# Expert layer of a two-block network: gathered rows as the loaded operand over split up weights

## The chip, the cores and the metric

One Trainium2 chip, one core. The metric is the device time of one execution in microseconds, as the median of several runs. The whole network runs in one program, and the change touches its last stage only.

## The reference, cut to what matters

The network has two blocks over a sequence of 512 tokens with 1024 features, in float32. The last step is a layer of 32 experts; each token goes to two of them.

```python
def hier_moe(h, w_rg, b_rg, w_re, b_re, w_up, w_down):      # h (512, 1024)
    ...
    combine = jnp.sum(jax.nn.one_hot(expert_id, N_EXPERTS) * w2[..., None], axis=1)
    out = jnp.zeros_like(h)
    for n in range(N_EXPERTS):                               # 32
        a, b = jnp.split(h @ w_up[n], 2, axis=-1)            # w_up[n] (1024, 512)
        out = out + combine[:, n:n + 1] * ((jax.nn.silu(a) * b) @ w_down[n])   # w_down[n] (256, 1024)
    return out
```

## The kernel before

`moe` (L4217 on) runs four program blocks one after the other: `route` (logits and the choice of experts), `place` (which token stands in which slot), `experts` and `combine`. The change is in `experts`, with its buffers in `moe`.

**Blocks of rows.** Slots are grouped in blocks of 96 rows (`ROWS`), each of one expert. 32 blocks run here, one per expert; the code provides for up to 42. Steps 0 and 1 are written out, the middle ones stand in a loop of pairs (`each_block`), the last two are written out again. A buffer has two sides and block n uses side n mod 2. Tiles of 128 features are numbered c (8 of them, `KD`); the expert's hidden width is 256, so the up product has 512 columns.

**What happens to one block.**
- POOL gathers its 96 rows of 4 KB from the normalised rows in HBM (L4010, an indirect DMA).
- PE turns them into columns: eight transposes into PSUM (`turn_rows`, L4024); DVE copies them to `expert_x` in two copies of 384 (`columns`, L4119).
- PE makes the up product (`first`, L4035): 4 groups of 128 outputs x 8 tiles, the up weights loaded as the left operand (128x128), 96 columns moved, in plain f32. Each such matmul shows as two instructions in the profile, 64 in all. The result stands feature by row, so the hidden values need no turning.
- ACT makes the silu (L4071), DVE multiplies (`gated`, L4127), ACT casts the product to fp32r (L4086) and DVE takes the rest (`split_hidden`).
- PE makes the down product (`second`) as three fp32r products (`product`, L384 to L386: high x high, high x low, low x high), 12 matmuls with 96 columns loaded and 512 moved. The down weights were split before: ACT casts (L4079), DVE subtracts (`split`, through `rest`, L379).
- ACT copies the result to `expert_y` (L4097), SP stores it.

**The order, written out by hand.** All engines work strictly through their lists and are tied by counting semaphores.
- PE, step n: `first(n+1)`, `turn_rows(n+2)`, `second(n)`.
- ACT, step n: silu and hidden cast of n+1, result copy of n, cast of the down weights of n+1.
- DVE, step n: gate and hidden rest of n+1, columns of n+2, rest of the down weights of n+1.
- SP, step n: load the down weights of n+1 (L3973) once an older set is split, load the up weights of n+2 (L3970) once the up product of n is done, store block n-1 (L3980). The up weights of the first two experts are loaded in `route` (`first_experts`, L4260).

```python
                if inside(n, 2):
                    expert = expert_of(later(n, 2))
                    sp.wait_ge(e.up_done, at_block(n, 1, 1))
                    load_up(later(n, 2), expert)
```

The up weights are loaded with partition p holding row p of each of the eight tiles, so each piece is one row of 512 values, 2 KB; rows of the down weights are 4 KB. Both rings of two up loads (2 MB each) are `k.ring`.

Of the kernel before, what the change touches and what calls it, by code (L numbers as in the profile page):

```python
# [19 lines left out]
F32R = mybir.dt.float32r  # L20
U32 = mybir.dt.uint32
I32 = mybir.dt.int32
ALU = mybir.AluOpType
# [3769 lines left out]
FTE = EF // P  # L3793

# [122 lines left out]
def experts(k, r, rows_dram, y_dram, up, dn, e):  # L3917
# [4 lines left out]
    wu = A["w_up_2"][0].rearrange("e (t p) n -> e p t n", p=P)  # L3922
    wd = A["w_down_2"][0].rearrange("e (t p) n -> e p t n", p=P)

    XB, UB, YB = 0, 2, 4
# [8 lines left out]
    def pair(n, per):  # L3934

        return n[0] * per + (n[1] // 2 + 1) * per if isinstance(n, tuple) else (n // 2 + 1) * per

# [22 lines left out]

    with nc.Block(no_gpsimd_drain=True) as block:
        @block.sync
        def _(sp):
# [5 lines left out]
            def load_up(n, expert):  # L3969
                sp.dma_start(up[side(n)], wu[bass.ds(expert, 1)].rearrange("o p t n -> p (o t) n")).then_inc(e.up_loaded[side(n)], 16)  # L3970
# [26 lines left out]
            each_block(sp, before, step)  # L3997
            store((before, 3, 4))
# [18 lines left out]
        def _(pe):  # L4017
            def turn_rows(n):
# [291 lines left out]
```

## Time and profile before

| what | value |
|---|---|
| median of 3 runs | 2733.13 us (2729.95 to 2734.3) |
| span of the profiled execution | 2731.6 us |
| mean granted clock of TensorE over the span | 0.973 of full |
| busy in the span: PE, DVE, ACT, POOL | 2544.9, 1481.8, 1020.1, 226.4 us |
| expert stage, first cast to end of the last down product | 2345.2 to 2703.0 us |
| up loads in the stage | 30 of 2048 KB, median 11.4 us from issue to landing (the page counts 32, with the two in `route`) |

The profiled execution's own time is its span: 2731.6 us from the first to the last instruction, 1.5 us below the median of the runs. Times inside the trace count from the start of the span. Busy times of different engines overlap. PE is the matmul stream, PEld the loading of the left operand, which runs beside it. A matmul's duration in a row holds its pipeline latency, so what one costs in a stream is the distance between starts.

### The profile page before, as it was taken

Reading aid. Unit: us, or ns where it says so; the run is one execution under the profiler, and the core shown is the slowest. Engines: PE = TensorE matmul, PEld = TensorE weight load, DVE = VectorE, ACT = ScalarE, POOL = GpSimd, SP = SyncE. Lnnn points to the kernel's source line nnn. Section 1 sums busy time; section 2 is a strip of 40 time slices with the busy share of each in tenths; the row PEclk is TensorE's granted clock in tenths of the full one; section 3 lists DMA queues with packets and bytes.
Section 4 is the critical chain, followed back from the end, with each engine's and each line's share of the span. In section 5 each row is a group of like instructions: output and inputs, shape, how many; then the busy total and the mean of one; then the engine's idle time right before and its main releaser. Section 6 shows DMA issues by size and latency. Waiting matters only on the chain. (4 is left out here: it accounts for less than half of the span.)

```text
span 2731.6 us, 34315 instructions
## 1 busy us (share of the span) xinstructions
PE 2544.9 (93%) x12689; PEld 2032.0 (74%) x12689; DVE 1481.8 (54%) x2251; ACT 1020.1 (37%) x1706; POOL 226.4 (8%) x260
## 2 busy tenths in 40 slices
PE   6999997789999999999999999999898988799995
PEld 5777786667888885766788887687586767699994
DVE  5766445654555534744555544477897564433333
ACT  3423342334544425423444433433334522133331
POOL 0000001000000000000000000555141000111111
PEclk9999999999999999999999999999999998799997
DMA  4122231032333321112333422222021013699995
GB/s 144 70 85 93 93 108 51 28 139 77 92 92 96 137 93 63 62 62 78 93 92 100 127 96 93 95 82 93 32 86 38 31 71 108 226 372 375 371 375 200
DMA packets 212513, 329.04 MB, mean 120 GB/s; under 512 B 13873, under 2 KB 110033, under 8 KB 212401
## 3 DMA queue, kind: packets, MB, share of 16 engines
q1 hardware_dynamic: 206784, 310.43, 33.1%
q0 software_dynamic: 4736, 16.78, 2.0%
q8 instruction: 70, 1.15, 0.2%
q10 hardware_dynamic: 881, 0.34, 0.0%
q14 instruction: 42, 0.34, 0.0%
HBM read 298.43 MB, written 29.10 MB: 120 GB/s over the span
## 5 line engine op out<-in xcount | busy, mean ns | idle before, releaser
L384 PE MATMUL ps<-ffn_parts 128*128 128x512 f32 x1056 | 411.6, 390 | 2.5 <-DVE ffn_parts L379 1.7
L386 PE MATMUL ps<-ffn_parts 128*128 128x512 f32 x1056 | 410.9, 389 | 0.0
L385 PE MATMUL ps<-ffn_parts 128*128 128x512 f32 x1056 | 410.8, 389 | 0.0
L4035 PEld LDWEIGHTS ps<-expert_x,ring 128*128 128x128 f32 x2048 | 235.0, 193 | 8.1 <-DVE expert_x L4119 3.3
L4035 PE MATMUL ps<-expert_x,ring 128*128 128x96 f32 x2048 | 234.9, 276 | 3.8 <-DVE expert_x L4119 3.0
L384 PEld LDWEIGHTS ps<-ffn_parts 128*128 128x128 f32 x1056 | 198.2, 188 | 46.5 <-issue 2.6
L386 PEld LDWEIGHTS ps<-ffn_parts 128*128 128x128 f32 x1056 | 198.2, 188 | 41.4
L385 PEld LDWEIGHTS ps<-ffn_parts 128*128 128x128 f32 x1056 | 198.2, 188 | 40.8
L379 DVE TENSOR_TENSOR ffn_parts<-ring,ffn_parts 128x1024 fp32r<-128x1024 f32 x132 | 157.7, 1223 | 117.9 <-ACT ffn_parts L2334 107.4
L379 POOL TENSOR_TENSOR w_lo<-ring,w_hi 128x512 fp32r<-128x512 f32 (+1 forms) x112 | 160.0, 1433 | 720.9 <-ACT w_hi L543 720.6
L2385 DVE SCALAR_TENSOR_TENSOR y_tmp<-ps,pcol,y_tmp 128x511 f32<-128x511 f32 x88 | 61.9, 745 | 214.0 <-ACT y_tmp L2318 214.0
L379 DVE TENSOR_TENSOR front_w_lo<-ring,front_w_hi 128x512 fp32r<-128x512 f32 x104 | 71.5, 688 | 138.6 <-ACT front_w_hi L925 138.4
L925 ACT CAST front_w_hi<-ring 128x512 fp32r<-128x512 f32 x104 | 63.9, 618 | 219.8 <-PE ps L386 219.7
L301 PE MATMUL ps<-brow,ident 128*128 128x512 f32 x238 | 119.1, 641 | 22.6 <-PEq L1827 6.1
L543 ACT CAST w_hi<-ring 128x512 fp32r<-128x512 f32 (+1 forms) x112 | 68.2, 610 | 185.4 <-PE ps L386 178.0
L379 DVE TENSOR_TENSOR expert_down_lo<-moe_down,expert_down_hi 128x1024 fp32r<-128x1024 f32 x64 | 75.5, 1222 | 96.4 <-ACT expert_down_hi L4079 96.4
L3331 DVE SCALAR_TENSOR_TENSOR conv_gate<-conv_u,pcol,conv_gate 128x512 f32<-128x512 f32 x120 | 114.2, 999 | 1.8
L384 PE MATMUL ps<-kept_hi,w_hi 128*128 128x512 f32 x256 | 101.5, 396 | 3.7 <-POOL w_lo L379 2.5
L2318 ACT ACTIVATE y_tmp<-ps,pcol 128x512 f32<-128x512 f32 x88 | 63.7, 774 | 109.7 <-PE ps L386 109.5
L384 PE MATMUL ps<-front_h_hi,front_w_hi 128*128 128x512 f32 (+1 forms) x232 | 97.5, 420 | 4.4 <-ACT hst L1256 2.7
L301 PEld LDWEIGHTS ps<-brow,ident 128*128 128x128 f32 x238 | 46.2, 205 | 74.5 <-issue 73.9
L384 PE MATMUL ps<-wo_hi,lhs_hi 128*128 128x512 f32 x256 | 100.5, 393 | 0.4 <-DVE lhs_lo L379 0.4
(636 smaller groups left out, 5210.1 us busy)
## 6 DMA issues: line engine op xcount, KB each, us to landing
ring<-in_w_up SPq DMA_DIRECT2D x32, 2048.0 KB, 11.4
ring<-in_ffn_w_up SPq DMA_DIRECT2D x88, 512.0 KB, 4.9
moe_down<-in_w_down SPq DMA_DIRECT2D x32, 1024.0 KB
ring<-in_ab_w_in SPq DMA_DIRECT2D x13, 2048.0 KB, 7.7
ring<-in_w_in SPq DMA_DIRECT2D x11, 2048.0 KB, 7.9
ring<-in_ffn_w_down SPq DMA_DIRECT2D x10, 2048.0 KB, 7.7
ring<-in_c_w_in SPq DMA_DIRECT2D x6, 2048.0 KB, 8.0
expert_results<-expert_y SPq DMA_DIRECT2D x32, 384.0 KB, 7.7
```

The source lines that it names most:

```text
L301: k.nc.tensor.matmul(k.ps[:, bank, :], k.ident[:, :], k.brow[:, 0:BANK], start=True, stop=True)
L379: return engine.tensor_tensor(lo, whole, hi.bitcast(F32), ALU.subtract)
L384: nc.tensor.matmul(out, left[0], right[0], start=start, stop=False, **more)
L385: nc.tensor.matmul(out, left[0], right[1], start=False, stop=False, **more)
L386: return nc.tensor.matmul(out, left[1], right[0], start=False, stop=stop, **more)
L543: nc.scalar.copy(part(w_hi, p), chunk(j)[:, rows, cols]).then_inc(k.w_hi_ready.sem, 1)
L925: k.nc.scalar.copy(self.part(0, p), self.raw(p)).then_inc(k.w_hi_ready.sem, 1)
L2318: last = nc.scalar.activation(ybuf[:, s, half, :], bank(s, half), ACT.Identity, bias=column(bias, i, s, half), scale=column(tap1, i, s, half))
L2385: nc.vector.scalar_tensor_tensor(out=ybuf[:, s, half, 1:T], in0=bank(s, half)[:, 0:T - 1], scalar=column(tap0, i, s, half), in1=ybuf[:, s, ...
L3331: nc.vector.scalar_tensor_tensor(out=y[:, j, :], in0=u[:, j, i:i + T], scalar=tap[:, n:n + 1], in1=y[:, j, :], op0=ALU.mult, op1=ALU.add)
L4035: last = nc.tensor.matmul(k.ps[:, UB + s, m * ROWS:(m + 1) * ROWS], up[s][:, c, m * P:(m + 1) * P], e.x[:, s, c, :], start=(c == 0), stop= ...
```

## The change

- The roles of the up product's operands are exchanged: the 96 columns of the gathered rows are loaded, and the 512 columns of the up weights are moved. The result stands row by feature (96x512, one PSUM bank).
- Six of the eight feature tiles are multiplied as three fp32r products, so ACT and DVE split the up weights (`split_up`, three pairs of tiles per block, 128x1024 each, one buffer for all blocks) and the columns (`split_x` on ACT, `columns` on DVE). The last two tiles (`WHOLE`) stay in f32 and need no splitting.
- Partition p now holds rows 2p and 2p+1 of each pair of tiles, so a piece of an up load is two rows, 4 KB. The load is parted in two DMAs: the six split tiles first (signal `up_loaded`), the two whole ones later (`whole_loaded`). The transposes of the rows read every second feature to match.
- The hidden rows have to be turned: `turn_hidden`, two transposes, after `second(n)`.
- The order of each engine is new. SP waits for the splitting of n (not its product) to issue the first part of n+2, stores n-2, and issues the rest and the down weights of n+2. ACT and DVE begin their step with the down weights.
- Buffers: `expert_rows` and `expert_y` use `y_tmp`, silu, hidden and zeros use `h_cm`, to make room for the split up weights.

```diff
+WHOLE = 2
+SPLITS = (KD - WHOLE) // 2
...
+def up_rows(w):
+
+    return w.rearrange("e (t p b) n -> e p t (b n)", p=P, b=2)
...
+    wu = up_rows(A["w_up_2"][0])
...
+            def load_up(n, expert, tiles, signal):
+                sp.dma_start(up_runs(up[side(n)])[:, tiles, :], wu[bass.ds(expert, 1)].rearrange("o p t n -> p (o t) n")[:, tiles, :]).then_inc(signal[side(n)], 16)
...
             def step(n):
-                if inside(n, -1) and inside(n, 1):
-                    expert = expert_of(later(n, 1))
-                    sp.wait_ge(e.down_split, at_block(n))
-                    load_down(later(n, 1), expert)
-                if inside(n, 2):
+                more = inside(n, 2)
+                if more:
                     expert = expert_of(later(n, 2))
-                    sp.wait_ge(e.up_done, at_block(n, 1, 1))
-                    load_up(later(n, 2), expert)
-                if inside(n, -1):
-                    store(later(n, -1))
+                    sp.wait_ge(e.up_split, at_block(n, SPLITS, SPLITS))
+                    load_up(later(n, 2), expert, SPLIT_ROWS, e.up_loaded)
+                if inside(n, -2):
+                    store(later(n, -2))
+                if more:
+                    sp.wait_ge(e.whole_done, at_block(n, 1, 1))
+                    load_up(later(n, 2), expert, WHOLE_ROWS, e.whole_loaded)
+                    sp.wait_ge(e.down_split, at_block(n, 1, 1))
+                    load_down(later(n, 2), expert)
...
+            store((before, 2, 4))
...
-                    last = nc.tensor.transpose(k.ps[:, XB + c // NT, (c % NT) * ROWS:(c % NT + 1) * ROWS], e.rows[0:ROWS, s, c * P:(c + 1) * P], k.ident[0:ROWS, 0:ROWS])
+                    features = e.rows[0:ROWS, s, (c // 2) * 2 * P:(c // 2 + 1) * 2 * P].rearrange("r (p b) -> r b p", b=2)[:, c % 2, :]
+                    last = nc.tensor.transpose(k.ps[:, XB + c // NT, (c % NT) * ROWS:(c % NT + 1) * ROWS], features, k.ident[0:ROWS, 0:ROWS])
...
+                out = k.ps[0:ROWS, UB + s, :]
                 pe.wait_ge(e.x_ready, at_block(n, 1, 1))
-                pe.wait_ge(e.up_loaded[s], pair(n, 16))
+                pe.wait_ge(e.whole_loaded[s], pair(n, 16))
                 if not early(n, 2):
                     pe.wait_ge(e.hidden, at_block(n, 1, -1))
-                for m in range(2 * FTE):
-                    for c in range(KD):
-                        last = nc.tensor.matmul(k.ps[:, UB + s, m * ROWS:(m + 1) * ROWS], up[s][:, c, m * P:(m + 1) * P], e.x[:, s, c, :],
-                                                start=(c == 0), stop=(c == KD - 1), skip_group_check=True)
-                last.then_inc(e.up_done, 1)
+                for c in range(WHOLE):
+                    last = nc.tensor.matmul(out, e.x_whole[:, s, c, :], up[s][:, KD - WHOLE + c, :], start=(c == 0), stop=False)
+                last.then_inc(e.whole_done, 1)
+                for q in range(SPLITS):
+                    pe.wait_ge(e.up_split, at_block(n, SPLITS, q + 1))
+                    for c in (2 * q, 2 * q + 1):
+                        last = product(nc, out, [x[:, s, c, :] for x in (e.x_hi, e.x_lo)], [w[:, c, :] for w in (e.up_hi, e.up_lo)], False, c == 2 * SPLITS - 1)
+                    last.then_inc(e.up_done, 1)
...
+            def turn_hidden(n):
+                s = side(n)
+                pe.wait_ge(e.hidden, at_block(n, 1, 1))
+                if not early(n, 1):
+                    pe.wait_ge(e.hid_split, at_block(n))
+                for j in range(FTE):
+                    last = nc.tensor.transpose(turned_hidden()[:, j * ROWS:(j + 1) * ROWS], e.hid[0:ROWS, s, j * P:(j + 1) * P], k.ident[0:ROWS, 0:ROWS])
+                last.then_inc(e.hid_turned, 1)
...
+                if inside(n, 1):
+                    turn_hidden(later(n, 1))
...
+            def split_up(n, q):
+                s = side(n)
+                if q == 0:
+                    act.wait_ge(e.up_loaded[s], pair(n, 16))
+                if not early(n, 1):
+                    act.wait_ge(e.up_done, at_block(n, SPLITS, q + 1 - SPLITS))
+                nc.scalar.copy(e.up_hi[:, 2 * q:2 * q + 2, :], up[s][:, 2 * q:2 * q + 2, :]).then_inc(e.up_cast, 1)
+
+            def split_x(n):
+                s = side(n)
+                act.wait_ge(e.turned, at_block(n, 1, 1))
+                if not early(n, 2):
+                    act.wait_ge(e.up_done, at_block(n, SPLITS, -SPLITS))
+                for first, end in X_SPLIT:
+                    last = nc.scalar.copy(e.x_hi[:, s, first:end, :], turned_x(first, end))
+                last.then_inc(e.x_cast, 1)
...
+            def step(n):
                 if inside(n, 1):
                     split_down(later(n, 1))
-
-            def at_block_pairs(n):
-                return n[0] * 16 + 16 * (n[1] // 2) if isinstance(n, tuple) else 16 * (n // 2)
-
+                if inside(n, 2):
+                    split_up(later(n, 2), 0)
+                    split_up(later(n, 2), 1)
+                if inside(n, 1):
+                    silu(later(n, 1))
+                if inside(n, 2):
+                    split_x(later(n, 2))
+                    split_up(later(n, 2), 2)
+                result(n)
+                if inside(n, 1):
+                    split_hidden(later(n, 1))
+
...
+            def split_up(n, q):
+                s = side(n)
+                dve.wait_ge(e.up_cast, at_block(n, SPLITS, q + 1))
+                rest(nc.vector, e.up_lo[:, 2 * q:2 * q + 2, :], up[s][:, 2 * q:2 * q + 2, :], e.up_hi[:, 2 * q:2 * q + 2, :]).then_inc(e.up_split, 1)
...
-                    dve.wait_ge(e.up_done, at_block(n, 1, -1))
-                for half in range(2):
-                    c = slice(half * NT, (half + 1) * NT)
-                    last = nc.vector.tensor_copy(e.x[:, s, c, :], k.ps[:, XB + half, 0:NT * ROWS].rearrange("p (c m) -> p c m", c=NT))
+                    dve.wait_ge(e.up_done, at_block(n, SPLITS, -SPLITS))
+                dve.wait_ge(e.x_cast, at_block(n, 1, 1))
+                nc.vector.tensor_copy(e.x_whole[:, s, :, :], turned_x(KD - WHOLE, KD))
+                for first, end in X_SPLIT:
+                    last = rest(nc.vector, e.x_lo[:, s, first:end, :], turned_x(first, end), e.x_hi[:, s, first:end, :])
                 last.then_inc(e.x_ready, 1)
...
             def step(n):
                 if inside(n, 1):
+                    split_down(later(n, 1))
+                if inside(n, 2):
+                    split_up(later(n, 2), 0)
+                    split_up(later(n, 2), 1)
+                if inside(n, 1):
                     gated(later(n, 1))
-                    split_hidden(later(n, 1))
                 if inside(n, 2):
                     columns(later(n, 2))
+                    split_up(later(n, 2), 2)
                 if inside(n, 1):
-                    split(later(n, 1))
-
+                    split_hidden(later(n, 1))
...
+        e.rows, e.y = (k.ytmp[:, 2 * n:2 * n + 2, :] for n in range(2))
+        e.x_hi, e.x_lo = (sb("expert_x_" + name, [P, 2, KD - WHOLE, ROWS], F32R, c) for name in ("hi", "lo"))
+        e.x_whole = sb("expert_x_whole", [P, 2, WHOLE, ROWS], to=c)
+        e.up_hi, e.up_lo = (sb("expert_up_" + name, [P, KD - WHOLE, BANK], F32R, c) for name in ("hi", "lo"))
...
-                sp.dma_start(up[n], A["w_up_2"][0][n].rearrange("(t p) n -> p t n", p=P)).then_inc(e.up_loaded[n], 16)
+                for tiles, signal in ((SPLIT_ROWS, e.up_loaded), (WHOLE_ROWS, e.whole_loaded)):
+                    sp.dma_start(up[n].rearrange("p (t b) n -> p t (b n)", b=2)[:, tiles, :], up_rows(A["w_up_2"][0])[n][:, tiles, :]).then_inc(signal[n], 16)
```

## Rows read from the trace of the kernel before

**Rows 1.** Windows: stretch, length, busy PE, PEld, DVE, ACT, POOL, clock, DMA, GB/s.

```profile
2414.52:2520.19 105.67, 105.67 (x843) 97.44 (x842) 40.02 (x60) 36.41 (x61) 11.17 (x20) 1.00 1.04 372
2680.00:2690.00 10.00, 9.15 (x74) 8.27 (x72) 3.33 (x5) 2.96 (x4) 0.00 (x0) 1.00 0.28 95
2690.00:2703.00 13.00, 8.38 (x26) 4.97 (x25) 3.07 (x4) 3.65 (x7) 0.00 (x0) 0.74 0.10 30
```

**Rows 2.** Timeline of PE over one block, 2510 to 2524 us.

```profile
2512.73 7.28 PE L4035 MATMUL ps<-expert_x,ring 128*128 128x96 f32 x64
2519.85 0.83 PE L4024 MATMUL ps<-ident,expert_rows 96*128 96x96 f32 x8
2520.46 0.45 PE L384 MATMUL ps<-expert_down_hi,expert_hid_hi 128*96 128x512 f32 x1
...
2523.30 0.92 PE L4035 MATMUL ps<-expert_x,ring 128*128 128x96 f32 x7
```

**Rows 3.** Waits, 2330 us to the end: the longest two of PE.

```profile
PE ps L384 <- DVE expert_down_lo L379: 4.6, 1, 4.6
...
PE ps L4035 <- DVE expert_x L4119: 3.0, 2, 1.9
```

**Rows 4.** Landing of up loads issued at 2382.82, 2393.39, 2435.65, 2657.55 (line L3970).

```profile
DMA to landing us min/median/max: 12.7/12.7/12.7
...
DMA to landing us min/median/max: 12.1/12.1/12.1
...
DMA to landing us min/median/max: 11.1/11.1/11.1
...
DMA to landing us min/median/max: 10.8/10.8/10.8
```

**Rows 5.** A matmul of f32 with 512 columns: timeline at 136 us, and its line.

```profile
136.02 1.88 PE L1147 MATMUL ps<-x_tm,q_region 128*128 128x512 f32 x4
...
L1147 PE MATMUL ps<-x_tm,q_region x24: 590/592/592, 136.0 to 159.7; 128*128 128x512 f32 x24
```

**Rows 6.** Groups by line and form over the ten blocks of rows 1.

```profile
L379 DVE TENSOR_TENSOR expert_down_lo<-moe_down,expert_down_hi 128x1024 fp32r<-128x1024 f32 x20 | 23.6, 1222 | 31.1 <-ACT expert_down_hi L4079 31.1
L4079 ACT CAST expert_down_hi<-moe_down 128x1024 fp32r<-128x1024 f32 x20 | 20.0, 1052 | 0.0
...
L4097 ACT COPY expert_y<-ps 96x512 f32<-96x512 f32 x20 | 10.7, 583 | 23.9 <-PE ps L386 23.9
...
L379 DVE TENSOR_TENSOR expert_hid_lo<-expert_hid,expert_hid_hi 128x192 fp32r<-128x192 f32 x10 | 3.6, 359 | 4.2 <-ACT expert_hid_hi L4086 4.2
...
L4086 ACT CAST expert_hid_hi<-expert_hid 128x192 fp32r<-128x192 f32 x10 | 3.5, 352 | 4.2 <-DVE expert_hid L4127 4.2
```

**Rows 7.** Groups by line and form, whole span: two forms out of the stage.

```profile
L3060 ACT COPY scratch<-ps 128x384 f32<-128x384 f32 x8 | 3.8, 478 | 6.6 <-PE ps L2979 6.6
...
L379 DVE TENSOR_TENSOR kept_lo<-mem_cm,kept_hi 128x256 fp32r<-128x256 f32 x8 | 9.1, 1210 | 1.3 <-ACT kept_hi L545 1.3
```

**Rows 8.** The page, DMA issues: loads of 2 MB in rows of 2 KB and 4 KB.

```profile
ring<-in_w_in SPq DMA_DIRECT2D x11, 2048.0 KB, 7.9
ring<-in_ffn_w_down SPq DMA_DIRECT2D x10, 2048.0 KB, 7.7
```

**Rows 9.** DMA view of 2488 to 2510 us in 40 slices of 0.55 us: rates.

```profile
GB/s 399 458 380 454 380 395 391 413 406 395 395 421 346 272 264 279 279 398 417 417 425 432 410 410 380 391 350 410 402 406 402 391 283 220 287 320 402 406 439 372
```

**Rows 10.** Timeline of all engines, at the stage's start and end.

```profile
2345.15 1.99 ACT L4079 CAST expert_down_hi<-moe_down 128x1024 fp32r<-128x1024 f32 x2 [24.66 <-PEq L3801]
...
2360.74 0.40 SPq L3970 DMA_DIRECT2D ring<-in_w_up  x1
...
2694.05 2.00 ACT L4079 CAST expert_down_hi<-moe_down 128x1024 fp32r<-128x1024 f32 x2
2697.55 0.74 PE L384 MATMUL ps<-expert_down_hi,expert_hid_hi 128*96 128x512 f32 x1 [4.57 <-DVE expert_down_lo L379]
2702.36 0.59 PE L386 MATMUL ps<-expert_down_hi,expert_hid_lo 128*96 128x512 f32 x1
```

More of the change, by code:

```diff
@@ L3936, in pair, with pairs_before @@
         return n[0] * per + (n[1] // 2 + 1) * per if isinstance(n, tuple) else (n // 2 + 1) * per
+    def pairs_before(n):
+        return n[0] * 16 + 16 * (n[1] // 2) if isinstance(n, tuple) else 16 * (n // 2)
     def pair_before_last(queue):
@@ L3959, in inside, with up_runs, turned_x, turned_hidden @@
         return n[1] + d < n[2] if isinstance(n, tuple) else n + d >= 0
+    def up_runs(ap):
+        return ap.rearrange("p (t b) n -> p t (b n)", b=2)
+    def turned_x(first, last):
+        half = first // NT
+        return k.ps[:, XB + half, (first % NT) * ROWS:(last - half * NT) * ROWS].rearrange("p (c m) -> p c m", m=ROWS)
+    def turned_hidden():
+        return k.ps[:, HB, 0:FTE * ROWS]
     with nc.Block(no_gpsimd_drain=True) as block:
@@ L4065, in _, with split_hidden @@
         def _(act):
+            def split_up(n, q):
[13 more added lines that the diff above has]
+                last.then_inc(e.x_cast, 1)
             def silu(n):
                 s = side(n)
-                act.wait_ge(e.up_done, at_block(n, 1, 1))
+                act.wait_ge(e.up_done, at_block(n, SPLITS, SPLITS))
                 if not early(n, 2):
                     act.wait_ge(e.hidden, at_block(n, 1, -1))
-                nc.scalar.activation(e.silu[:, s, :], k.ps[:, UB + s, 0:FTE * ROWS], ACT.Silu).then_inc(e.silu_ready, 1)
+                nc.scalar.activation(e.silu[0:ROWS, s, :], k.ps[0:ROWS, UB + s, 0:EF], ACT.Silu).then_inc(e.silu_ready, 1)
+            def split_hidden(n):
+                s = side(n)
+                act.wait_ge(e.hid_turned, at_block(n, 1, 1))
+                if not early(n, 2):
+                    act.wait_ge(e.down_done, at_block(n, 1, -1))
+                nc.scalar.copy(e.hid_hi[:, s, :], turned_hidden()).then_inc(e.hid_cast, 1)
             def split_down(n):
@@ L4079, in split_down, with result @@
                     nc.scalar.copy(e.dn_hi[:, s, j, :], dn[s][:, j, :]).then_inc(e.down_cast, 1)
-            def split_hidden(n):
+            def result(n):
                 s = side(n)
-                act.wait_ge(e.hidden, at_block(n, 1, 1))
-                if not early(n, 2):
-                    act.wait_ge(e.down_done, at_block(n, 1, -1))
-                nc.scalar.copy(e.hid_hi[:, s, :], e.hid[:, s, :]).then_inc(e.hid_cast, 1)
-            def step(n):
-                s = side(n)
-                if inside(n, 1):
-                    silu(later(n, 1))
-                    split_hidden(later(n, 1))
                 act.wait_ge(e.down_done, at_block(n, 1, 1))
                 if not early(n, 2):
-                    act.wait_ge(e.y_stored[s], at_block_pairs(n))
+                    act.wait_ge(e.y_stored[s], pairs_before(n))
                 for half in range(2):
@@ L4241, in moe @@
+        e.up_hi, e.up_lo = (sb("expert_up_" + name, [P, KD - WHOLE, BANK], F32R, c) for name in ("hi", "lo"))
+        flat_h = k.h[:, :, :].rearrange("p c t -> p (c t)")
+        e.silu, e.hid = (flat_h[:, n * 2 * EF:(n + 1) * 2 * EF].rearrange("p (s f) -> p s f", s=2) for n in range(2))
         e.dn_hi, e.dn_lo = (sb("expert_down_" + name, [P, 2, FTE, D], F32R, c) for name in ("hi", "lo"))
         e.hid_hi, e.hid_lo = (sb("expert_hid_" + name, [P, 2, FTE * ROWS], F32R, c) for name in ("hi", "lo"))
-        e.zeros = sb("zeros", [P, D], to=c)
@@ L4248, in moe @@
         e.y_zeroed, e.y_ended = (k.new_count(name).sem for name in ("y_zeroed", "y_ended"))
-        e.turned, e.x_ready, e.up_done, e.silu_ready, e.hidden, e.down_cast, e.down_split, e.hid_cast, e.hid_split, e.down_done, e.y_ready = (
-            k.new_count(name).sem for name in ("rows_turned", "columns_ready", "up_done", "silu_ready", "hidden_ready", "down_cast", "down_split", "hidden_cast",
-                                               "hidden_split", "down_done", "y_ready"))
+        e.turned, e.x_cast, e.x_ready, e.up_cast, e.up_split, e.whole_done, e.up_done, e.silu_ready, e.hidden, e.hid_turned = (
+            k.new_count(name).sem for name in ("rows_turned", "columns_cast", "columns_ready", "up_cast", "up_split", "whole_done", "up_done", "silu_ready",
+                                               "hidden_ready", "hidden_turned"))
@@ L4252, in moe @@
+        e.down_cast, e.down_split, e.hid_cast, e.hid_split, e.down_done, e.y_ready = (
+            k.new_count(name).sem for name in ("down_cast", "down_split", "hidden_cast", "hidden_split", "down_done", "y_ready"))
         down = sb("moe_down", [P, 2, FTE, D], to=c)
```

50 lines of the change are left out of this document (29 added, 21 removed).

## The prediction

> **What bounds the kernel now.** The page shows PE busy for 93% of the span, so I went to the expert stage, the only one the change touches. By the windows view, in ten blocks (105.67 us) PE is busy for all of it, DVE for 40.0, ACT for 36.4, the DMA share is 1.04 at 372 GB/s and the clock is full [rows 1]. Two resources look full at once, so the next views had to tell which one sets the pace. The timeline of PE shows one block: the up product 7.12 us (from 2512.73 to 2519.85), eight transposes 0.61, and then the down product, 12 instructions in 2.84 (2520.46 to 2523.30), 0.237 each; from one block to the next 10.57 us [rows 2]. The waits of PE hold no DMA at all, only two short waits for columns and one of 4.6 us at the end [rows 3]. So PE sets the pace. How far is DMA behind it? The landing time of the up load tells. It is issued once per block, always at the same point of PE's work, so if it lands earlier from block to block, the queue is shrinking. Over four blocks it falls from 12.1 to 11.1 us [rows 4]: 0.25 per block, so the transfers of one block take 10.57 - 0.25 = 10.32 us. In between it jumps up again; over the whole stage, 26 blocks, it falls only from 12.7 to 10.8 us, 0.07 per block, so the jumps cost 0.18 each block on average and the mean is 10.50 [rows 4]. **DMA thus has only 0.07 to 0.25 us per block to spare.** Whatever PE saves beyond that falls to the transfers. In bytes: 2048 + 1024 KB of weights, 384 gathered, 384 stored are 3.93 MB, and 3.93 MB in 10.57 us are the 372 GB/s.
>
> **What PE saves.** Removed are 64 instructions of 114 ns (7.28/64), 7.12 us per block [rows 2]. Added: the two unsplit tiles, f32 with 512 columns, two instructions each. Rows of that form: four took 1.88 us with the last one's 0.59 in it, so (1.88 - 0.59)/3 = 0.43 apart [rows 5]; four are 1.72. Then 6 tiles x 3 products = 18 instructions of exactly the form of the down product (96 columns loaded, 512 moved), 0.237 each: 4.27. Then two transposes of the hidden rows, at 0.61/8 each, 0.15. Up is 6.0 instead of 7.1, and the block 1.72 + 4.27 + 0.61 + 2.84 + 0.15 = 9.6 instead of 10.57. The stride of two in the transposed rows stands in no row; I cost it at nothing, as the transposes' number and size stay, and at twice their time it would add 0.6 and bring PE level with the transfers, not past them.
>
> **What ACT and DVE get.** ACT adds three casts of 128x1024 (1.0 each [rows 6]), the cast of the columns out of PSUM (0.48 for 384 elements [rows 7], 0.35 for 192) and a silu that is 256 wide, not 192 (+0.05): 3.64 + 3.0 + 0.83 + 0.05 = 7.5. DVE adds three subtractions (1.18 each), turns two column copies of 384 (0.5 each) into one copy of 192 and two subtractions (about 0.35 + 0.55 + 0.36) and gates 256 wide (+0.07): 4.0 + 3.54 + 0.26 + 0.07 = 7.9 [rows 1, 6]. Both lie under 9.6. Their cover is the order of the work: the split halves of the up weights have one buffer, so pair q of block n+2 can be cast as soon as the products of pair q of block n+1 are done, and PE needs it only a block later, with over 6 us in hand. The column split is tighter: the transposes of n+2 end at 6.5 us in PE's step, ACT and DVE need 2.1 and may be 1 late by another pair, and PE wants the columns at 9.6. Nothing of this is on the path, by a margin of about half a microsecond.
>
> **What the transfers do.** Two things. First their length. An up load keeps its 2 MB but goes in runs of 4 KB, not 2. Alone, 2 MB in 2 KB rows (the mixer's input weights) land in 7.9 us and 2 MB in 4 KB rows (the FFN's down weights) in 7.7 [rows 8], so I take 0.2 off: 10.32 - 0.2 = 10.1, and with the jumps (0.18) 10.3. Against it: while rows are gathered, rates fall to 220 to 320 GB/s, in two low stretches here, one for each of two blocks [rows 9], and a run of twice the length that takes turns with a gathered row prolongs that stretch; at worst 0.4. Bounds for the block are 9.9 and 10.7; I take 10.35, near the landing rows. Second their start. Now the up load of block 2 waits for the whole up product of block 0, and goes out at 2360.74 [rows 10]. After the change SP waits only for the three split pairs of block 0: its weights are there when the stage starts at 2345.2, three casts and the last subtraction take 4.6, so it goes out at 2349.8, **11 us earlier**. SP's order (first part of up, store, last part, down) costs 0.4 per issue [rows 10], one issue more per block, which hides in the 10 us of a block. Each wait of SP (up_split, y_ready, whole_done, down_split) comes in the order in which the work ends, so nothing due stands behind a later one.
>
> **The end of the stage.** Now PE waits 4.57 us for the last down split, since ACT casts it (2.0) after the result copy of block 30, and then does the last down product at half clock, 5.4 us instead of 2.8 [rows 1, 10]. After the change that cast comes first in the step. What is late next is the split of the hidden rows, behind the result copy: 1.07 + 0.35 + 0.36 = 1.8 us [rows 6]. That is 2.8 + 2.6 = 5.4 us saved.
>
> **The sum.** Thirty blocks are loaded in the stage. Last split part of up landed: 2349.8 + 29 x 10.35 + 4.0 (1.5 of 3.93 MB) + 2.1 (what a lone 2 MB load takes beyond its bytes: 7.7 - 5.6) = 2656.1. From there: two casts and subtractions 3.4, and the column work behind them 1.8, 5.2 in all; up 6.0; down of block 30 and the hidden transposes 3.0; the wait 1.8; the last down product 2.8: 18.8, rounded up to 19 for semaphores. The end of the last product moves from 2702.95 to 2675.1: 27.8 us. All that follows (copy, store, combine) stays. The profiled span is 2731.6, 1.5 below the median of 2733.13; I take the gain off the median: 2705.3, so **2705.5**. Split up: PE alone would save 31 x 1.0 = 31 us plus the 5.4 and a shorter first block, and the transfers take back some 12. The first ten blocks or so run at PE's 9.6, since the stream began early, and then PE waits, about 0.75 us per block, for columns that stand on ACT and DVE behind a load.
>
> A rule against the sum: the row shows 372 GB/s held through the stage [rows 1]. The Trainium skill (DMA: Bandwidth & Descriptors, Where 436 GB/s comes from) puts HBM at about 358 GB/s per core. By that a block could not be shorter than 3.93 MB/358 = 11.0 us as an estimate. The trace is already below that, so the measurement decides; the page's single-core table reaches more.
>
> **The rivals.**
> - The transfers don't shorten, or the gather stretch grows (the rule above pushes the same way): 10.8 per block. Sum 2349.8 + 29 x 10.8 and so on: 13 later, 2718.5. For it: a shared queue was never seen with 4 KB runs beside the gather. Against: fewer packets, equal bytes. Chance 0.17.
> - The transfers fall to 9.8 or less once they no longer queue, and PE's 9.6 is the bound: 31 + 5.4 + 3 us at the start, about 40: 2693. For: the jumps and the 1.04 share may be crowding. Against: the drift of 0.25 is steady. Chance 0.13.
> - Slower: ACT and DVE become the bound, since the up halves have one buffer and both engines work strictly in order. Place: columns of n+2 behind two pairs of up and the gate. To cost more than is gained, the period must pass 11.25, that is 0.9 above the transfers; ACT and DVE instructions would have to take 1.36 times their rows. It would happen if DVE is slowed by its neighbour: a subtraction of 256 elements took 1210 ns where POOL worked beside it [rows 7]. Here POOL works 1.1 us per block [rows 1], so at most 1 us is at risk. At 1.4 times: 11.1 to 11.4 per block, about 2741. Chance 0.07.
> - It doesn't do what it says: the early issue is blocked or the landing of the first part waits for the old point; 11 us less, 2716. Chance 0.05.
> - A half clock in each block, from PE's new waits. A wait of 0.85 us stood in 2680 to 2690, at clock 1.00 [rows 1]; 4.57 us of it brought 0.74. I give it no chance of its own.
>
> **The numbers.** My forecast, a bound by transfers at 10.1 to 10.6, has 0.58: 2698 to 2713. The range takes in both DMA rivals in most of their width: 2692 to 2724. Below 0.2% (5.5 us, what a measurement of this kernel can tell) counts as the same: faster 0.88, same 0.04, slower 0.08.
>
> **What would show it.** Right: up matmuls of 96x512, period 9.6 in the first ten blocks and 10.2 to 10.5 later, DMA share still 1.0, GB/s about 380, first up load 11 us earlier, PE waiting below 1 us per block for columns, no half clock at the end. Wrong: DMA share below 0.95 with PE full (PE bound), ACT or DVE over 9 us busy per block, or packets of 2 KB still in the stage.

## The result, and the profile after

| | before | after |
|---|---|---|
| median of runs on the same chip (4 each) | 2732.15 us (2729.95 to 2734.3) | 2702.06 us (2700.03 to 2712.49) |
| span of the profiled execution | 2731.6 | 2701.4 |
| first cast of the stage to the end of its last product | 2345.15 to 2702.95: 357.8 | 2341.53 to 2672.5: 331.0 |
| from block to block | 10.57 | 9.74 |

The ratio is 0.9901, 95% interval 0.988 to 0.9922: 1% faster, inside the forecast range. Of the 30.2 us between the two spans, 26.8 were saved in the stage and 3.6 lie ahead of it. Those 3.6 are not the change's: 1.1 us are there already at 2295 us, where both kernels issue the same instructions, and 2.5 come from 64 router matmuls (L3710), which took 9.26 us in this execution and 11.78 in the other, since more of them ran at full clock (medians 279 and 408 ns). When the changed kernel ran again (e0_after below) its first product began at 2355.02 instead of 2350.99.

The windows view over twice ten blocks answers to [rows 1], same columns. The third row is the wait at the end:

```profile
2403.64:2501.04 97.40, 97.40 (x442) 65.92 (x441) 76.03 (x101) 73.15 (x110) 11.21 (x20) 1.00 1.03 389
2501.04:2598.44 97.40, 97.40 (x442) 65.93 (x441) 76.06 (x101) 73.14 (x110) 11.19 (x20) 1.00 1.03 404
2669.00:2674.00 5.00, 2.98 (x12) 1.86 (x12) 0.36 (x1) 1.12 (x3) 0.00 (x0) 1.00 0.27 79
```

PE is busy for all of both stretches. DVE has 7.6 us of work per block (forecast 7.9) and ACT 7.3 (7.5). A block needs 3.93 MB. In the first ten blocks the transfers move 389 GB/s, which is 3.79 MB in 9.74 us, so they fall behind by 0.14 MB per block, and what was loaded ahead covers it. In the second ten they move 404 GB/s, and that is 3.93 MB. So the engine that I expected to wait doesn't wait at all. The waits of PE agree: between 2385 and 2640 us there is none. But the lead is used up. From 2450 us on, ACT finds an up load not yet landed now and then, for 0.4 us at most (total, times, longest):

```profile
ACT expert_up_hi L4114 <- DMA ring<-in_w_up: 1.7, 6, 0.4
```

The changed kernel thus ends with PE as the bound and the transfers level with it.

PE's timeline over one block, as in [rows 2]:

```profile
2501.04 1.88 PE L4061 MATMUL ps<-ring,expert_x_whole 128*96 128x512 f32 x4
2502.36 0.80 PE L384 MATMUL ps<-expert_up_hi,expert_x_hi 128*96 128x512 f32 x1
2503.00 0.39 PE L385 MATMUL ps<-expert_up_lo,expert_x_hi 128*96 128x512 f32 x1
...
2506.93 1.08 PE L4050 MATMUL ps<-ident,y_tmp 96*128 96x96 f32 x8
2507.79 0.46 PE L384 MATMUL ps<-expert_down_hi,expert_hid_hi 128*96 128x512 f32 x1
...
2510.61 0.33 PE L4075 MATMUL ps<-ident,h_cm 96*128 96x96 f32 x2
2510.78 1.88 PE L4061 MATMUL ps<-ring,expert_x_whole 128*96 128x512 f32 x4
```

From start to start: the up product takes 5.89 (2501.04 to 2506.93), the eight transposes 0.86 (to 2507.79), the down product 2.82 (to 2510.61), the two transposes of the hidden rows 0.17: 9.74. The split products stand 0.231 apart (2503.00 to 2506.93 is 17 of them in 3.93). Against the forecast of 9.6 the transposes are the one item that grew, from 0.61 to 0.86.

The start and the end of the stage, against [rows 10], from the timeline of all engines:

```profile
2341.53 2.94 ACT L4114 CAST expert_up_hi<-ring 128x1024 fp32r<-128x1024 f32 x3 [24.66 <-PEq L3810]
...
2346.27 8.98 SPq L3992 DMA_DIRECT2D ring<-in_w_up  x2
...
2350.99 3.73 PE L4061 MATMUL ps<-ring,expert_x_whole 128*96 128x512 f32 x4 [1.99 <-DVE expert_x_lo L379]
...
2669.54 0.45 PE L384 MATMUL ps<-expert_down_hi,expert_hid_hi 128*96 128x512 f32 x1 [1.72 <-DVE expert_hid_lo L379]
...
2672.13 0.39 PE L386 MATMUL ps<-expert_down_hi,expert_hid_lo 128*96 128x512 f32 x1
```

The first up load goes out 4.7 us after the stage's first cast, where it was 15.6 (2360.74 - 2345.15): the 11 us of the forecast. At the end PE waits 1.72 us for the split of the hidden rows, as named, and the last down product keeps the full clock (1.00 in the third row of the windows). Not foreseen is the 3.73: the first four f32 products ran at half clock (0.50 from 2349.5 to 2356.3). Ahead of it PE had waited 1.21 us for the rows and then, from 2349.01, 1.99 for their columns.

Put together, the stage's 26.8 us by stretches (start of one block's up product to another's):

| stretch | before | after | saved |
|---|---|---|---|
| first cast to up product of block 0 | 8.03 | 9.46 | -1.43 |
| block 0 to block 2 | 22.19 | 23.43 | -1.24 |
| block 2 to block 31 (29 steps) | 307.44 | 284.32 | 23.12 |
| block 31 to the end | 20.14 | 13.78 | 6.36 |

The third row is 28 steps of 0.83 us each. The last step takes 11.6 us in both kernels: PE stands idle ahead of its up product, 0.85 us before and 1.70 after, with nothing named that it waits for. The fourth row holds 1.2 us for the shorter up product of block 31.

### The profile page after: what moved, and what is told of

The parts are those of the page before. It is cut to its first block and busy times, and to the rows that moved or that the text cites. A ratio compares the mean times of both kernels' runs of the same rounds, so it can differ in the third digit from the quotient of the medians.

```text
span 2701.4 us, 32454 instructions
## 1 busy us (share of the span) xinstructions
PE 2514.5 (93%) x11409; PEld 1926.1 (71%) x11409; DVE 1595.8 (59%) x2379; ACT 1137.8 (42%) x1866; POOL 228.2 (8%) x260
## 5 line engine op out<-in xcount | busy, mean ns | idle before, releaser
L379 DVE TENSOR_TENSOR expert_up_lo<-ring,expert_up_hi 128x1024 fp32r<-128x1024 f32 x96 | 116.1, 1220 | 9.2 <-ACT expert_up_hi L4114 8.9
L4114 ACT CAST expert_up_hi<-ring 128x1024 fp32r<-128x1024 f32 x96 | 101.0, 1054 | 46.1 <-PEq L3810 24.7
L385 PE MATMUL ps<-kept_lo,w_hi 128*128 128x512 f32 x256 | 101.1, 395 | 0.0
L386 PE MATMUL ps<-kept_hi,w_lo 128*128 128x512 f32 x256 | 100.9, 394 | 0.0
```

What stands on the lines that cost most here:

```text
L379: return engine.tensor_tensor(lo, whole, hi.bitcast(F32), ALU.subtract)
L385: nc.tensor.matmul(out, left[0], right[1], start=False, stop=False, **more)
L386: return nc.tensor.matmul(out, left[1], right[0], start=False, stop=stop, **more)
L4114: nc.scalar.copy(e.up_hi[:, 2 * q:2 * q + 2, :], up[s][:, 2 * q:2 * q + 2, :]).then_inc(e.up_cast, 1)
```

## The experiments

Two theories stand after the result. **A:** the transfers have ample room now, and PE is the bound at 9.74, a quarter microsecond of it from the stride of two in the transposed rows. **B:** the transfers are just under their limit, and anything that shortens PE further is taken back by them. Beside these: what is it that made the transfers faster, the 4 KB runs, the early issue, or something else? "Mean period" below is the distance of up products, over blocks 11 to 30 unless another stretch is named. Where a recorded expectation speaks of a theory A or B, it means its own.

**e1_runs_2k.** Runs of 2 KB again, hence adjacent features (the diffs show the main lines only).

```diff
-    return w.rearrange("e (t p b) n -> e p t (b n)", p=P, b=2)
+    return w.rearrange("e (t p) n -> e p t n", p=P)
-   features = e.rows[...].rearrange("r (p b) -> r b p", b=2)[:, c % 2, :]
+   features = e.rows[0:ROWS, s, c * P:(c + 1) * P]
```

> The changed kernel with the up weights again in runs of 2 KB (row p of each tile) and the transposes reading adjacent features. Theory A, the transfers ran at 9.74 us per block only because of the 4 KB runs: a block takes 10.1 to 10.4 us, PE waits 0.6 to 0.9 us per block for columns, the DMA rate stays near 380 GB/s, and the kernel takes 8 to 16 us more than the changed one (2710 to 2718). Theory B, the transfers had the room before, and only PE sets the pace: the stride of two leaves the transposes (0.86 back to 0.61), the block takes 9.5 us and the kernel about 7 us less than the changed one (2695).

Measured: 2706.64 us (2704.52 to 2710.09), ratio 0.9911 [0.9894, 0.9927]. The period is 9.50 in blocks 2 to 8, so the stride did cost a quarter microsecond. Then it grows, with steps of up to 11.1, and has a mean of 9.95. Neither expectation came true: the period lies between the two, and the time is that of the changed kernel run again (2706.27, ratio 0.9912, below). Its windows and its waits of PE from 2385 to 2640 us show PE waiting for columns:

```profile
2420.00:2500.00 80.00, 78.83 (x361) 51.68 (x360) 61.65 (x82) 56.63 (x89) 11.85 (x16) 1.00 1.04 393
2500.00:2580.00 80.00, 77.22 (x352) 50.33 (x351) 59.96 (x80) 55.98 (x88) 12.99 (x16) 1.00 1.04 392
```

```profile
PE ps L4061 <- DVE expert_x_lo L379: 3.8, 9, 0.8
ACT expert_up_hi L4114 <- DMA ring<-in_w_up: 34.4, 17, 3.4
```

The second line says where the columns were held up: ACT waited 34.4 us for up loads, against 1.7 in the changed kernel. The second stretch holds 2.78 us without a matmul: this is the course that I had forecast for the change itself (full pace at first, then waits of up to 0.8 us for columns), only at 9.95 rather than 10.35.

**e2_plain_turn.** Adjacent features alone, runs stay at 4 KB (the products then pair other features with the weights' rows, so the output is another one). It tells the stride from the run.

> The changed kernel with the transposes reading adjacent features, while the weights stay in 4 KB runs (the features of rows and weights no longer match, so this changes what is computed; only the time is read). If the stride of two is what makes eight transposes take 0.86 us and not 0.61, they take 0.61 here and, where PE sets the pace, a block takes 9.49 us instead of 9.74, 7 to 8 us in all. If the stride is not it, both stay. If the transfers are already at their limit at 9.74, the transposes shrink but the block does not.

Measured, one run: 2710.11 us; period 9.49 in the first eight blocks, mean 9.94. Its timeline has the transposes back at 0.61 (2506.41 to 2507.02):

```profile
2506.41 0.82 PE L4050 MATMUL ps<-ident,y_tmp 96*128 96x96 f32 x8
2507.02 0.45 PE L384 MATMUL ps<-expert_down_hi,expert_hid_hi 128*96 128x512 f32 x1
```

Runs of 4 KB (9.94) and of 2 KB (9.95) give the same period, so the longer run alone doesn't make these transfers faster.

**e3_short_4k and e4_short_2k.** The third product of the split (low columns by high weights) is left out, so PE has 6 x 0.23 = 1.4 us less per block; once with 4 KB runs and once with 2 KB runs and adjacent features. The transfers must then set the period.

```diff
-   last = product(nc, out, [x_hi, x_lo], [up_hi, up_lo], False, c == 2 * SPLITS - 1)
+   nc.tensor.matmul(out, e.x_hi[:, s, c, :], e.up_hi[:, c, :], start=False, stop=False)
+   last = nc.tensor.matmul(out, e.x_hi[:, s, c, :], e.up_lo[:, c, :], start=False, stop=...)
```

> The changed kernel without the third product of the up part (low columns times high weights left out for six tiles), so PE has 6 x 0.23 = 1.39 us less per block: 8.35. What the block then takes is the time of whatever comes second. If the transfers in 4 KB runs are it: 9.3 to 9.7 us per block, PE waiting about 1 us each; the 9.74 was then barely PE's. If ACT and DVE are it (7.4 and 7.7 us busy per block): near 8.4.

> As the run without the third product, but with the weights in 2 KB runs and adjacent features: the time of the transfers alone in the old runs. If the length of the runs decides the transfers' speed, 10.1 to 10.4 us per block, 0.5 or more above the 4 KB run. If it does not, the same as the 4 KB run within 0.15.

Measured, one run each: 2707.72 and 2710.46 us. The period of e3 is 8.4 to 8.5 in three early steps, then 10.17, above both of its expected values; that of e4 is 10.24, within the 0.15 of e3 that was to mean that the run's length doesn't decide. With PE 1.4 us per block shorter the kernel is no faster, and its blocks late in the stage are longer than the unshortened kernel's 9.74. e3's windows:

```profile
2420.00:2500.00 80.00, 69.06 (x296) 43.95 (x295) 58.10 (x79) 53.82 (x87) 13.04 (x16) 0.98 1.03 381
2500.00:2580.00 80.00, 70.43 (x302) 44.85 (x300) 57.20 (x76) 54.24 (x86) 15.53 (x16) 0.98 1.03 388
```

PE has 10 us free in 80 and the transfers still move only 381 to 388 GB/s, less than the 404 of the changed kernel. So B holds, in an odd form: the rate of the transfers isn't fixed. In the changed kernel it is 389 and then 404 while PE holds the blocks at 9.74 in both stretches, and it is 381 to 388 here, where PE leaves them free. Per block the transfers by themselves take 10.17 to 10.24 us, close to the 10.35 of the forecast.

**e0_after and e5_late_issue.** The changed kernel again, and the same with SP's wait for the first part of an up load put back to the point where the whole up product is done.

```diff
-   sp.wait_ge(e.up_split, at_block(n, SPLITS, SPLITS))
+   sp.wait_ge(e.up_done, at_block(n, SPLITS, SPLITS))
```

> The changed kernel once more, on the chip of this group, as the base of the others. If its 9.74 us per block is PE's own work, the profile shows 9.74 again in all blocks and the time stays near 2702. If it was a lucky meeting of transfers, single blocks of 10 us and more appear and the time goes to 2705 to 2710, near the run with 2 KB runs.

> The changed kernel with the first part of the up load of n+2 issued only when the up product of n is done, as before the change. Theory A, the early issue carries the gain (transfers near their limit, a stream begun 11 us earlier): PE waits for split pairs or columns, some 5 to 11 us more than the changed kernel. Theory B, PE sets the pace with a whole block of slack in the queue: within 3 us of the changed kernel.

Measured: e0 2706.27 (2705.09 to 2709.46), ratio 0.9912 [0.9895, 0.993], 9.74 in every step from block 2 to block 30. e5 2717.99 (2716.11 to 2722.21), ratio 0.9952 [0.9934, 0.9969]. SP's timeline, e0 and then e5:

```profile
2350.36 8.93 SPq L3992 DMA_DIRECT2D ring<-in_w_up  x2
```

```profile
2361.84 0.95 SPq L3992 DMA_DIRECT2D ring<-in_w_up  x2
```

The early issue is worth 11.7 us in the median, a little more than expected. That this is nearly the 11.5 us between the two issues is chance. In e5 every block's load is issued later, and its stage began 2.1 us earlier, so against the first up product the first load is 13.6 us later. From that product to the end of the last one the traces show 17.0 us more. The two steps after block 2 take 12.5 and 11.5 instead of 9.74, 4.5 us in all (PE waits and the first products run at half clock, 0.91 over 2380 to 2400). Blocks 4 to 30 add 9.8 (mean period 10.22 at 386 to 387 GB/s), the last step and the end 2.8. A stream without its lead makes PE wait, and then runs at the rate of e3.

**e7_gather_128.** What differs between 404 and 386? The packets do. The mean durations below come from the packet records of 2420 to 2640 us (medians are 84 ns for 2 KB of weights and 159 for 4 KB):

```
kernel     2 KB load  4 KB load/store  gathered 4 KB   GB/s
before        94 ns        160 ns          223 ns       373
after          -           166             183          399
e0_after       -           166             183          399
e1            89           162             185          393
e2             -           167             200          393
e3             -           170             208          386
e4            90           161             211          386
e5             -           169             197          389
```

Where the gather of 96 rows meets weight loads, in stretches of 2 to 4 us per block, its packets take some 200 to 250 ns, the weights' packets slow down too and the rate falls to about 290 to 340. In the changed kernel the gather meets the store of 96 rows in every second block from 2550 us on, and there its packets take 159 to 162 ns at 408 to 425 GB/s; in the blocks between they take 186 to 198. Weights go to 128 partitions, gather and store to 96. So this experiment gathers 128 rows (32 of them unused): more bytes, the same width as the weights.

```diff
-   nc.gpsimd.indirect_dma_start(e.rows[0:ROWS, s, :], ..., ap=e.slot_token[0:ROWS, s:s + 1], axis=0))
+   nc.gpsimd.indirect_dma_start(e.rows[:, s, :], ..., ap=e.slot_token[:, s:s + 1], axis=0))
```

> The changed kernel with the gather widened to 128 rows (the 32 extra ones are row 0, read by nobody), so that each of the 16 DMA engines writes the same eight partitions as in a weight load and not six. Theory P, packets of loads and gather slow each other (200 to 250 ns instead of 159) because a gather of 96 rows writes from another engine to the partitions that a load is writing: packets stay at 159 to 165 ns during the gather, its stretch runs near 410 GB/s. Theory Q, it is two queues on one engine: they are slow as before, and the stretch only gets longer with 128 rows. The time: P 0 to 2 us less than the changed kernel, since PE sets the pace there; Q 0 to 8 us more.

Measured: 2703.51 (2700.14 to 2708.11), ratio 0.9896 [0.9876, 0.9917], 9.74 from block 2 to block 30. The DMA view over 2445 to 2490 us in 40 slices, e0_after and then this one:

```profile
GB/s 422 411 411 419 360 295 324 408 419 419 411 415 426 284 306 368 422 419 415 422 411 408 317 317 401 422 422 419 411 415 419 371 408 419 426 422 419 408 415 368
```

```profile
GB/s 422 411 419 426 426 411 411 426 411 419 422 415 415 430 422 422 411 408 422 422 422 419 415 422 426 408 419 415 415 430 422 411 415 426 415 411 422 419 426 422
```

The dips are gone, every kind of packet takes 159 to 160 ns, and the rate is 418 GB/s. ACT no longer waits for an up load between 2385 and 2640 us (3.1 us in e0). PE's 9.74 leaves no use for it here, and the time isn't measurably other than e0's.

**e8_best.** e7 with 2 KB runs and adjacent features, to have PE at 9.5.

> The changed kernel with 2 KB runs, adjacent features and the gather of 128 rows. PE needs 9.49 us per block. Theory P: the transfers keep up (3.93 MB and the 0.13 MB more at 405 GB/s are 10.0 us at 2 KB packets, so at best level with the run of 96 rows at 9.95): 9.7 to 10.0 us per block, the same as or 0 to 5 us less than the 2 KB run. Theory Q: 10.2 to 10.5 us per block, 8 to 15 us more than the 2 KB run.

Measured: 2707.39 (2702.85 to 2710.18), ratio 0.9915 [0.9894, 0.9935]; the first blocks at 9.49, later 9.94. The windows say 408 GB/s, and with the wider gather a block has 4.06 MB: 4.06 MB/408 is 9.95 us. Here the run does count: clean 4 KB packets bring 419 GB/s, clean 2 KB packets (86 ns mean) 408. ("Clean" is a packet that takes no longer than its median, 159 ns for 4 KB and 84 for 2 KB.)

**e6_before_4k.** The kernel before with 4 KB runs and, as these demand, the stride of two in its transposes.

> The kernel before with one part of the change alone: up weights in 4 KB runs and the transposes with a stride of two. PE sets the pace there, so runs that travel faster bring nothing, and the stride costs 0.25 us in each of 32 blocks: 10.82 us per block, 8 us more than before (2740). Packets: if shorter ones were what made the old transfers slow, the landing of the up loads falls below 10.6 us and stays; if it is the gather of 96 rows, its stretch stays near 300 GB/s.

Measured: 2737.91 (2736.0 to 2745.34), ratio 1.0028 [1.0018, 1.0037], slower. Its timeline shows the transposes at 0.89 (2506.34 to 2507.23) and blocks of 10.84:

```profile
2506.34 1.10 PE L4025 MATMUL ps<-ident,expert_rows 96*128 96x96 f32 x8
2507.23 0.45 PE L384 MATMUL ps<-expert_down_hi,expert_hid_hi 128*96 128x512 f32 x1
...
2510.07 7.28 PE L4036 MATMUL ps<-expert_x,ring 128*128 128x96 f32 x64
2517.18 1.10 PE L4025 MATMUL ps<-ident,expert_rows 96*128 96x96 f32 x8
```

The stride costs 0.27 us per block here, by itself this time (0.25 in the changed kernel): 31 x 0.27 is 8 us, and 7.2 were measured. The landings of the up loads don't fall below 10.6 us and stay there: in the stage they lie between 9.8 and 12.2. While rows are gathered the rate is still 302 to 342 GB/s. So the shorter runs were not what slowed the old transfers.

**e11_before_128.** The kernel before with the wider gather, to see what its landing times and DMA share were worth as measures.

> The kernel before with the gather widened to 128 rows, the weights in 2 KB runs. If the slow packets come from the 96 rows alone, all packets keep their short times (84 and 159 ns), the stretch of the gather runs at 400 GB/s and more, a block's transfers take 9.9 to 10.0 us in spite of 0.13 MB more, and the DMA shows idle time for the first time (share below 1.0). The time stays with the kernel before (within 3 us), as PE sets the pace.

Measured, one run: 2734.73 us, blocks of 10.57. Width alone isn't enough here. The packets of every second gather take 159 to 171 ns (about 220 before), and those of the gathers between take 176 to 228, though they too meet little but 2 KB weight packets. The mean over 2420 to 2640 us is 178 against 223. What the two kinds of block differ in is not known. The up loads still land after 10.9 to 12.1 us, with a DMA share of 1.02 to 1.03 at 385 GB/s. The idle time that I expected to appear didn't. So the share doesn't tell how much faster the queue could go: it is 1.03 here, and 1.03 at 419 GB/s in e10 below.

**e10_short_128.** e3 with the wider gather: PE short, packets clean.

> The changed kernel with the gather of 128 rows and without the third product of the up part: the time of the transfers alone, with clean packets of 4 KB. 4.06 MB at 417 to 420 GB/s are 9.7 us per block; against 10.17 with the gather of 96 rows. If the transfers of the 96 rows were slow for another reason: above 10.0.

Measured, one run: 2693.09 us; period 9.30 in blocks 2 to 11 and 9.66 later, against e3's 9.67 and 10.17, although 3% more bytes are moved. Windows:

```profile
2420.00:2500.00 80.00, 72.98 (x316) 46.30 (x314) 62.35 (x85) 58.94 (x95) 22.95 (x17) 1.00 1.03 419
2500.00:2580.00 80.00, 72.70 (x310) 45.94 (x311) 61.50 (x85) 58.16 (x93) 22.38 (x17) 1.00 1.03 419
```

419 GB/s and 4.06 MB make 9.7: the transfers set the period here, and no run had them faster. Beside weights in 4 KB runs, the width of the gather alone is worth 0.5 us per block as soon as the transfers are the bound.

**e9_start.** e7 with the first silu's table fetched during the first casts, and idle matmuls on PE while it waits at the start.

```diff
     turn_rows(0)
+    fill_wait(k, NBANKS - 1, 1)
     first(0)
     turn_rows(1)
     turn_hidden(0)
+    fill_wait(k, NBANKS - 1, 1)
...
+    nc.scalar.activation(e.silu[0:ROWS, 0, 0:1], k.ones[0:ROWS, 0:1], ACT.Silu)
```

> A version meant to beat both: the changed kernel with the gather of 128 rows, a silu of one column ahead of the first column cast (so that the table of 1.28 us is loaded while ACT waits for the gather) and two filling matmuls before first(0) and before first(1), against the half clock of those two blocks. The first two blocks took 23.4 us where two of the steady ones take 19.5. If the table and the clock are what that is: 1.3 less for the table and 1 to 3 less for the clock, 2 to 4 us under the run with the gather of 128 rows. If the fills only delay PE: the same or 1 us more.

Measured: 2702.79 (2695.26 to 2704.29), ratio 0.9886 [0.9865, 0.9907]. PE's timelines, e7 and then e9, at the first two blocks:

```profile
2356.18 3.73 PE L4063 MATMUL ps<-ring,expert_x_whole 128*96 128x512 f32 x4 [1.99 <-DVE expert_x_lo L379]
2367.97 3.65 PE L4063 MATMUL ps<-ring,expert_x_whole 128*96 128x512 f32 x4 [0.94 <-DVE expert_x_lo L379]
```

```profile
2354.29 3.73 PE L4063 MATMUL ps<-ring,expert_x_whole 128*96 128x512 f32 x4 [0.74 <-DVE expert_x_lo L379]
2365.85 1.96 PE L4063 MATMUL ps<-ring,expert_x_whole 128*96 128x512 f32 x4 [0.30 <-DVE expert_x_lo L379]
```

Block 1 now starts at full clock, block 0 still doesn't. From block 0 to block 2 it takes 21.4 instead of 23.3: 2 us in the trace, the low end of what was expected. The medians differ by 0.7, less than the runs can tell (the intervals of e7 and e9 overlap widely). e9 has the lowest ratio of all kernels of full work, and isn't measurably faster than the change as it was made.

## Why the prediction was right, and where it was not

The time was right, 2705.5 against 2702.06, and so was the saving in the stage, 27.8 against 26.8. The last 3 us lie ahead of the stage. But the course was another than the forecast's, and the total is right by luck. By my own count PE as the bound was to save 39.4 us (31 + 5.4 + 3), and I had the transfers take back 12 of them. They took back nothing. Instead PE's own saving was 12.6 smaller: 7.9 less in the steps, 5.7 less at the start, 1.0 more at the end.

- **The transfers at 10.35 per block set the pace: wrong.** This is the step that failed. As a time for the transfers left to themselves the figure was near: 10.17 (e3) and 10.24 (e4), with PE short. The error is "whatever PE saves beyond that falls to the transfers", that is, that this time holds whatever PE does. In the first ten blocks they did run at that pace (3.93 MB at 389 GB/s are 10.1 us), and the lead of the early issue covered the difference. Just there, where I had PE begin to wait, they reached 404 GB/s and 9.74. In e10, with the wider gather, 4.06 MB went in 9.66. What the block's transfers need depends on what the gather meets. The sign that I named for this case, a DMA share below 0.95 with PE full, never came: PE was full at a share of 1.03.
- **The rival "PE is the bound": what happened**, with other numbers. It was given 0.13 and 2693, 40 us saved. Its 31 x 1.0 were 29 steps with 23.1 in all, its 3 us at the start were -2.7, its 5.4 at the end 6.4.
- **The stride of two at nothing: wrong.** It costs 0.25 us per block, 8 us in all as long as PE sets the pace, shown from both sides by e2 (0.61 without it) and e6 (0.27 with it in the kernel before). The upper end that I named was 0.6. Doubling the distance between the elements of the loaded operand took a transpose from 0.076 to 0.108 us.
- **PE's other terms: right.** Two whole tiles 1.32 to the next start and the product after them 0.64, together 1.96 for 1.72 + 0.24; the split products 0.231 for 0.237; nothing for the new work of ACT and DVE, whose columns came in time in every block after the first two. ACT and DVE as the bound (the slower rival) is off by 2 us per block. The 1.36 in that rival doesn't follow from its numbers: 11.25/7.9 is 1.42 for DVE.
- **The early issue: right** in its 11 us at the issue and in its weight, 11.7 us in the time when undone (e5). But it pays another way. In the forecast it paid through the sum of the loads; in fact it gives the lead that covers the first ten blocks, so that PE never has to wait for the transfers.
- **The start of the stage: left out.** A longer wait for columns, half clock in the first products of block 0 (those of block 1 ran at half clock in part before the change too), and a table of 1.28 us fetched in the first silu, where the kernel before fetched it while ACT was idle: 2.7 us. e9 wins 2 us, mainly the half clock of block 1 (its first four products: 3.65 to 1.96).
- **The end: right.** PE's wait fell from 4.57 to 1.72 (1.8 named), the last product from 5.40 to 2.98 at full clock: 5.3 us of the 5.4 forecast. The other 1.0 in the table's last row is the up product of block 31, less the turning of the hidden rows.
- **4 KB runs: 0.2 us per block was too much.** With uneven packets they bring nothing that shows (e1 against e2, 9.95 and 9.94) and 0.07 in e4 against e3. Only with clean packets do they count, 419 against 408 GB/s. They cost 0.25 of PE through the stride. Still, e2 and e1, which save that quarter, lose it again to the transfers. From 2 KB runs the change would gain nothing that can be measured (ratio 0.9911 against 0.9912).

The changed kernel held 404 GB/s over ten blocks, and e7 and e10 held 418 to 419 over 80 us, a tenth of it stores. The rule that I weighed (the Trainium skill, DMA: Bandwidth & Descriptors, Where 436 GB/s comes from), some 358 GB/s of HBM per core, doesn't hold for this kernel on one core. The measurement decides.

Open is why the changed kernel, with PE at the same 9.74, comes into the favourable meeting of gather and store late in its stage, and why the blocks of e1, e2 and e3 don't stay in it. It may be that the transfers slip against PE until the two meet and PE's steady period then holds them there; that is argued from the packet records, not shown by a run that moves the phase alone. Open is also why the wider gather is clean in every block of the changed kernel, with 4 KB packets (e7) and with 2 KB (e8), and only in every second one in the kernel before (e11).

## What to carry to other kernels

When two resources look full, find out what each takes alone: make one of them shorter, as e3 does, and see what the block then takes. The DMA share doesn't tell; it was 1.03 to 1.04 at 372, 389, 404 and 419 GB/s. The drift of the landing times came near (10.32 to 10.50 against 10.24 for 2 KB runs), but it holds only for the way in which the transfers meet in that kernel. Where the transfers are the bound and loads go to 128 partitions, try a gather over 128 as well, even at the price of unused rows: it was worth 0.5 us per block here, and nothing measurable where PE was the bound. And when an operand's layout is turned for longer DMA runs, count what the stride costs the engine that reads it: here 8 us paid for a gain that didn't show.

## What was unexpected of the hardware

- A gather into 96 partitions beside loads into 128 slows both: its 4 KB packets took 183 to 223 ns on average instead of 159, and the rate fell to about 300 GB/s in stretches. With 128 rows in the changed kernel all packets took 159 to 160 ns on average and the rate was 418 GB/s, with more bytes moved. Only the width was varied; how the width acts is not shown, and in the kernel before (e11) it helped in every second block only.
- The same kernel moved 389 GB/s in ten blocks and 404 in the next ten, at the same period and the same DMA share of 1.03.
- Eight f32 transposes of 96 rows took 0.61 us with adjacent elements in the loaded operand and 0.86 to 0.89 with every second one.
- Waits of PE of up to 0.8 us per block left the granted clock at 1.00 in both stretches of e1. At the stage's start, after waits of 1.21 and 1.99 us with eight transposes between them, the clock was 0.50 and the first four f32 products took 3.73 us, twice the 1.88 of the later ones.
